# Small inputs fetched twelve weight units later, lower bounds computed at the end of the key query block

**Profile.** The page is one execution under the profiler, slowest core; times in us unless marked ns, Lnnn a source line. Parts: engine busy times, 40 slices in busy tenths (PEclk is TensorE's granted clock), DMA queues, the critical chain, the costliest instruction groups (busy, mean ns, idle before and its releaser), DMA issues.

```text
span 917.6 us, 12028 instructions; the slowest of 8 cores (909.2 to 917.6 us)
## 1 busy us (share of the span) xinstructions
PE 873.8 (95%) x4634; PEld 627.6 (68%) x4634; DVE 666.3 (73%) x798; ACT 565.4 (62%) x766; POOL 99.9 (11%) x83
## 2 busy tenths in 40 slices
PE   8996999999999999999999999999999989988884
PEld 7854888877889999999565555565565644444442
DVE  4984454468964442312899899999999999999885
ACT  5873444435322112311788988888888888888775
POOL 0000000001000000000000333342332330000011
PEclk9997999999999999999999999999999999999898
DMA  8999766612227338955999999999999999999993
GB/s 263 323 273 347 236 229 231 228 46 92 92 99 228 135 136 264 344 207 180 335 340 346 343 334 340 347 340 334 342 344 345 331 344 343 346 331 345 345 342 102
DMA packets 38179, 249.47 MB, mean 272 GB/s; under 512 B 4710, under 2 KB 5862, under 8 KB 9062
## 3 DMA queue, kind: packets, MB, share of 16 engines
q1 hardware_dynamic: 37453, 246.85, 79.2%
q10 hardware_dynamic: 669, 1.85, 0.7%
HBM read 248.16 MB, written 0.52 MB: 271 GB/s over the span
## 4 chain that ended last, share of the span: by engine, by line
PE 67%; DVE 16%; DMA 10%; ACT 4%; issue 2%; SPq 0%; ACTq 0%
DVE ring_lo L1086 12%; DMA ring<-in_weights 10%; PE bank L1631 9%; PE bank L1632 9%; PE bank L1633 9%; PE bank L1620 6%; PE bank L1595 3%; PE bank L1596 3%; PE bank L1598 3%; PE bank L1496 3%; PE bank L1498 3%; PE bank L1497 3%; PE bank L1545 2%; ACT w_hi L763 2%; DVE spare_lo L1086 2%
## 5 line engine op out<-in xcount | busy, mean ns | idle before, releaser
L1086 DVE TENSOR_TENSOR ring_lo<-ring,w_hi 128x1024 fp32r<-128x1024 f32 x353 | 434.7, 1278 | 84.4 <-ACT w_hi L763 84.0
L763 ACT ACTIVATE w_hi<-ring 128x1024 fp32r<-128x1024 f32 x353 | 362.2, 1056 | 98.8 <-PE bank L1633 43.6
L1631 PE MATMUL bank<-w_hi,n_hi 128*66 128x512 f32 x352 | 139.5, 396 | 0.7 <-DVE n_lo L1325 0.3
L1632 PE MATMUL bank<-w_hi,n_lo 128*66 128x512 f32 x352 | 138.3, 393 | 0.0
L1633 PE MATMUL bank<-ring_lo,n_hi 128*66 128x512 f32 x296 | 116.4, 393 | 0.0
L1646 PE MATMUL bank<-w_hi,f_both 128*128 128x512 f32 x172 | 77.1, 448 | 11.0 <-DVE ring_lo L1086 10.2
L836 ACT ACTIVATE mixed<-bank,gain 128x264 f32<-128x264 f32 x32 | 15.4, 482 | 115.5 <-PE bank L1598 115.5
L1169 DVE TENSOR_SCALAR mixed<-bank,gain 128x264 f32<-128x264 f32 x32 | 15.8, 493 | 86.8 <-PE bank L1598 86.8
L730 POOL TENSOR_TENSOR tap<-tap,tap 128x256 f32<-128x256 f32 x22 | 37.5, 1703 | 377.6 <-DVE tap L1335 376.7
L1631 PEld LDWEIGHTS bank<-w_hi,n_hi 128*66 128x66 f32 x352 | 48.0, 136 | 36.0 <-DVE ring_lo L1086 5.9
L1086 DVE TENSOR_TENSOR spare_lo<-spare,w_hi 128x1024 fp32r<-128x1024 f32 x51 | 62.5, 1262 | 10.1 <-ACT w_hi L763 10.0
(11 more groups left out here) (251 smaller groups left out, 1523.5 us busy)
## 6 DMA issues: line engine op xcount, KB each, us to landing
ring<-in_weights SPq DMA_DIRECT2D x191, 1024.0 KB, 17.5
spare<-in_weights SPq DMA_DIRECT2D x27, 1024.0 KB, 16.9
ring<-in_x_rows SPq DMA_DIRECT2D x7, 1024.0 KB, 5.4
xs<-in_x SPq DMA_DIRECT2D x6, 512.0 KB, 13.5
ring<-in_weights SPq DMA_DIRECT2D x5, 512.0 KB, 15.4
ring<-in_weights SPq DMA_DIRECT2D x5, 256.0 KB, 9.3
bias<-in_bias SPq DMA_DIRECT2D x1, 1056.0 KB
spare<-in_x_rows SPq DMA_DIRECT2D x1, 1024.0 KB, 6.0
```

Source lines behind the costliest of these rows:

```text
L763: nc.scalar.activation(high_part(n), raw(n), ACT.Copy).then_inc(hi_ready, 1)
L1086: nc.vector.tensor_tensor(low_part(n), raw(n), high_part(n).bitcast(F32), ALU.subtract).then_inc(lo_ready, 1)
L1631: nc.tensor.matmul(out, x_hi[:, kt, t0:t1], hi, start=kt == 0, stop=False)
L1632: nc.tensor.matmul(out, x_lo[:, kt, t0:t1], hi, start=False, stop=False)
```

**Starting point.**

- median of 3 runs: 919.23 us (912.81 to 920.27)
- the profiled execution: its time: 919.41 us
- its span, slowest core (all cores): 917.6 us (909.2 to 917.6)
- TensorE, VectorE, ScalarE, GpSimd busy: 95%, 73%, 62%, 11%
- granted clock, 8 cores: 0.985 to 0.992
- HBM traffic: 248.16 MB read, mean 271 GB/s over the span

**Computes.**

```python
proj = rmsnorm(h) @ w_in                        # q, f, i, g of HGRN2; q, k, v of attention
lb = cumsum(softmax(lb_logits, axis=0))[:DEPTH]
f = lb + (1 - lb) * sigmoid(f_pre)              # HGRN2: needs the lower bounds
s = einsum(qh, kc) + bias                       # attention: needs the bias
s = where(valid, s, finfo.min); pr = softmax(s)
h = h + concat([y_hg, y_att]) @ w_out
h = h + conv_ffn(rmsnorm(h), w_up, conv_w, conv_b, w_down)
h = h + sigmoid(rmsnorm(h) @ w_ple_gate) * (p @ w_ple_proj)
out = rmsnorm(h, final_norm)
```

**Change tried.** Lower-bound logits, HGRN2 gain and halo flag are fetched ahead of unit 24 instead of unit 8, and bias, masks and `p` ahead of unit 24 instead of unit 12. The identity stays ahead of unit 8. The lower bounds are computed at half 65, the last of the key query block, instead of half 16.

```diff
-LB_AT = LAST["K", 0] + 13
+LB_AT = LAST["KW", 0]
+LATE_UNIT = FIRST["KW", 0] // 2 + 12
...
                 if u == RING:
                     sp.dma_start(ident[:], eye).then_inc(eye_in, 16)
+                if u == LATE_UNIT:
                     sp.dma_start(lbl[:], lb_logits).then_inc(const_in, 16)
                     sp.dma_start(hgn[:], hg_gain).then_inc(const_in, 16)
                     sp.dma_start(flag[:], halo_flag).then_inc(const_in, 16)
-                if u == FIRST["KW", 0] // 2:
                     sp.dma_start(bias[0:T], bias_rows).then_inc(late_in, 16)
                     sp.dma_start(mask[:], masks).then_inc(late_in, 16)
                     sp.dma_start(p_own[:], pT).then_inc(late_in, 16)
```

**Outcome.** The edit saved 0.57% of the run time.

The changed kernel takes 912.83 us (median of all 11 runs), the kernel before, timed beside it, 917.23 us (median of all 11). The ratio is 0.9943, 95% interval 0.9926 to 0.9961: faster by 0.6%, about 5.2 us of 917.23. The profiled execution takes 910.87 us (span 909.1 us, before 917.6). Some executions of every kernel of this study, at 928 us and more (five of the eleven of the changed kernel, one of the eleven of before), run with the cores of one die, or of both, at a lower granted clock; they are kept out of what follows, and where a ratio still contains some of them, the single times are listed instead. The other times are 910.81 to 912.83 us (six, median 911.2) against 912.81 to 920.27 us (ten, median 917.1), 5.9 us apart: the gain is 5 to 6 us.

The account below looks back on a forecast made before the run. The prediction took the weight stream to bound the kernel's opening. It summed 5 us for transfers plus 2.5 us of clock minus 0.5 us for lower bounds to 7 us, forecasting 912 us, between 906 and 919.

Parts of the forecast that it names:

- a sum of 7 us: Whole kernel: 5 us for transfers taken out, plus 2.5 us of clock, minus 0.5 us for later lower bounds.
- The transfers taken out from ahead of the awaited unit: Opening weight stream: taking bias, mask and smaller inputs out of the queue ahead of TensorE's awaited unit saves 5 us.
- dearer than their bytes: Stretch 50 to 60 us: full DMA at only 270 GB/s suggests bias and mask transfers cost more than their size.
- The stall: TensorE's idle time ahead of the first key query block, 70 to 80 us, shrinks from 7.3 to about 2.3 us.
- 2.5 of the 3.9 us that the lower clock costs: Behind the stall: a shorter stop keeps most of the granted clock, returning 2.5 of 3.9 us.
- The new place of the transfers: Later stretch where TensorE is full and the DMA is not: the moved transfers cost nothing there.
- The later lower bounds: End of the key query block, near 180 us: some ten small VectorE operations and a ScalarE exponential cost 0.5 us.
- carried to the end: Behind 90 us TensorE is busy without a gap, so the opening's gain should last to the kernel's end.
- The strongest way to no gain: Opening: 4.00 us between landing and start not the stream's, stall and dip stay, lower bounds delay scores; 921 us.
- The clock's cost: The 10 us after 70 to 80: granted clock of 0.61 costs another 3.9 us at full busy time.

**Why the prediction was right, and where its terms were off.**

The forecast was 912 us between 906 and 919, from a sum of 7 us; measured were 912.83 us (median of 11, 911.2 for the six runs that are compared) and a ratio of 0.9943 (0.9926 to 0.9961), 5 to 6 us. Direction, place and mechanism held. The main cause of the gain: bias, masks and `p` (1,408 KB) no longer stand in the full DMA queue ahead of weight units 12 and 13. With these three transfers alone moved, the kernel took 911.4 to 913.1 us against 917.2 to 919.9 before, and TensorE's wait ahead of the first key query block (2.8 to 7.3 us on the eight cores in the first profile, 0 to 5.8 in a second) was gone on all cores.

That the time was met to within 1 us is in part luck. The 7 us were taken off 919.23 us, the median of three runs, and ten runs of the same kernel had a median of 917.1; and two errors in the sum, the first and third below, went opposite ways.

- The transfers taken out from ahead of the awaited unit were put at 5 us. That term was too small. Between units issued at 40 to 46 us and those at 58 to 62 us, with the transfers between them, the time from issue to landing rose by 4.2 to 9.8 us on the eight cores of the kernel before (mean 7.9; 10.6 to 20.2 us on core 0) and by 0.5 to 12.3 us in its second profile (mean 6.1); in the changed kernel it fell. Worked out for core 3: at 329 GB/s, the rate without them, their bytes are 1.44 MB / 329 GB/s = 4.4 us, and the full DMA moved 5.27 MB instead of 6.57 MB in the 20 us around them, another 1.3 MB / 329 GB/s = 4.0 us. The prediction had suspected that they are "dearer than their bytes", and still took their bytes over a rate, 5.1 us at the lower of two.
- The stall was to shrink from 7.3 to 2.3 us, and 2.5 of the 3.9 us that the lower clock costs were to come back. Both follow from the first term and missed the same way: the wait went to nothing and the clock stayed at 1.00 from 70 to 90 us on every core. On the core that the sum was taken from, the block starts 6.08 us earlier and runs 3.81 us shorter, 9.9 us where 7.5 were forecast.
- A step that the prediction never took worked against this: it read the wait of one core in one execution as that of the kernel. The 7.3 us were the largest of 16 values (two profiles, eight cores), whose means are 4.7 and 2.1 us. At 490 us the changed kernel is 7.6 us ahead of the first profile of before in the mean of the cores, and 4.0 us ahead of the second. The profiled execution of before was also a long one, 919.41 us against a median of 917.23. The time is that of the slowest core, whichever it is, and the gain in it, 5 to 6 us, lies below the 8.5 us by which the profiled spans differ.
- The new place of the transfers was to cost nothing, because the DMA is not full there. They did cost nothing, but the DMA is busy there: its share is 0.98 from 80 to 90 us, 0.87 and 0.98 in the 20 us behind. What carries the step is that TensorE does not wait for the units behind them: it is busy 10.00 of 10 us in each of these stretches.
- The later lower bounds were to cost 0.5 us. That did not show: the slowest core of the profile was 9.89 us ahead before them and 9.9 us behind them. In the 10 us in which they run VectorE is busy 4.72 instead of 3.56 us, and TensorE 10.00 in both.
- The gain was to be carried to the end. That held up to 490 us on that core (9.9 us). The last 1.4 us, down to 8.5 at the end of its span, are lost in the stretch behind, and the cause is open; another core kept more from 490 us to the end (6.2 us ahead there, 8.1 at the end), a third less (3.4 and 1.9).
- "The strongest way to no gain" was that the 4.00 us between the landing of unit 12 and the start of the block are not the stream's, so that stall and dip stay. Only 1.48 us of them were spent waiting for the stream: the rest are three operations of ScalarE, one after another. It wrote a high part, waited for unit 13, which TensorE needs only two halves later, wrote its high part, and then made the copy of the attention queries that the block needs. But the whole chain began with the landing of unit 12, 5.67 us after ScalarE had run out of work, and so it went with the delay of units 12 and 13. With that copy put ahead of the high part of unit 13 and all transfers left in place, the block starts 2.5 to 2.9 us before it would have in the old order, the wait has a mean of 0.3 us over the cores, and the one time that can be compared is 913.86 us. The Trainium skill (TensorE: Matmul & The Clock Gate, Architectural detail) says that ScalarE and VectorE are strictly first in, first out; this trace agrees, with the copy at 79.16 us behind a high part that waited until 78.20.
- The clock's cost was read rightly: 3.9 us forecast at full busy time, 3.81 us measured. After the wait of 7.3 us the granted clock was 0.61 over 80 to 90 us, and up to 87.4 us matmuls of 512 columns followed one another at 0.43 us instead of 0.23. That spacing is at the lower of two levels, 1.2 GHz against 2.4; the Trainium skill (TensorE: Matmul & The Clock Gate, What's actually happening) names the same two, and the spacing agrees. Equal waits did not cost the same: after 1.6 us core 0 of the second profile of before fell to 0.83 over 70 to 80, while core 1, after 1.6 us too, stayed at 1.00.

Not settled: whether fetching the small inputs later, or the bias as 64 and 2 rows instead of 66, would bring anything alone. Moved alone, the small inputs and the lower bounds gave 915.5 to 921.7 us against 917.2 to 919.9, and the split bias one time of 916.61 us, with waits inside the spread of the kernel before. Nor is it known why the price of the same transfers varies so much from core to core.

**What to carry to other kernels.**

In a weight stream that fills the DMA, an input that is needed late is paid by the units issued behind it; move it behind the last unit that something waits for. Two units later gave nearly as much here as twelve (ratio 0.9952 against 0.9943, intervals overlapping), with waits of 2.4 us left on one core. Where a chain ends in "issue", look at what the engine that makes the other operand is waiting for: here an engine held a copy that TensorE needed at once behind work for a unit that TensorE needed later, and the order alone gave most of what moving the transfers gave (one time, 913.86 us, and all eight cores of its profile). Before a wait in one profile is turned into microseconds of the kernel, read it on all cores, and if it can be had in a second execution: this one ranged from 0 to 7.3 us.

**What the runs showed of the hardware that was not expected.**

- In a full DMA queue 1,408 KB of other inputs, 1,056 KB of them as 66 rows of 16 KB, delayed the units behind them by 7.9 and 6.1 us in the mean of the cores of two profiles (0.5 to 12.3 on single cores), where their bytes are 4.4 us at the 329 GB/s that the stream otherwise reached in that stretch.
- The unit issued directly ahead of them was slower too: 13.3 us from issue to landing on core 0, against 10.6 us for the two before it; in the changed kernel both are 11.0 us.
- Issue itself took longer in the early queue: the three small inputs took SyncE 1.85, 1.87 and 2.65 us at 23.6 to 30 us, and 0.43, 0.43 and 0.50 us at 88 to 89 us in the changed kernel.
- The same code in two executions had TensorE waits of 2.8 to 7.3 and of 0 to 5.8 us at the same place.
